# Key chunks first: reordering the head of a weight stream, with larger first pieces, two tables and two waits per divided chunk

## The diff under test

Six things change. The stream begins with `xT 0`, `dk0 0`, `xT 1`, `dk0 1`, and only then come `dq0` and the gates; `xo` is issued behind those four, ahead of `dq0 0`. The first two chunks come in three pieces each (256, 256 and 512 KB), and both are rounded and divided by piece. The tables become two: `buckets` (one-hot rows with the relative bias beside them) and one of 128 x 753 that holds the other seven side by side, with the lambda row stored for every partition; POOL issues them when the first piece of `dk0 0` has landed. `bias`, `kT` and `lam` move up in `ORDER` with the key chunks. For divided chunks PE waits for the high part, runs the high products, and waits for the low part only ahead of its own; in `dk` chunks each of the three passes now walks all rows and the four accumulator banks before the next pass begins. In memory the tables take one region.

```diff
-FIRST = 3
+FIRST = 2
+PIECES = ((0, 1), (1, 2), (2, KH))
...
 ORDER = """
+chunk dk0 0; split xT 1; split dk0 1; bias 0; bias 1
+chunk dk0 1; xo; kT 0 0; kT 0 1; kT 0 2; kT 0 3; lam
 chunk dq0 0
-chunk dk0 0; xo; bias 0; bias 1
-chunk dq0 1; stage dq0; lam
-chunk gl0 0; split xT 1; fold dq0
+chunk dq0 1; stage dq0
+chunk gl0 0; fold dq0
 chunk gl0 1; stage gl0
-chunk gl1 0; split dk0 1; fold gl0
+chunk gl1 0; fold gl0
 chunk gl1 1; stage gl1
-chunk dk0 1; kT 0 0; kT 0 1; kT 0 2; kT 0 3; fold gl1
-chunk dq1 0; split dk1 0
+chunk dq1 0; fold gl1; split dk1 0
 chunk dq1 1; stage dq1; scores 0
...
-CHUNKS = [("dq0", 0), ("xT", 0), ("dk0", 0)] + [
-    s[1:] for s in SCHEDULE if s[0] == "split" or s[0] == "chunk" and s[1:] not in SPLIT_NO][1:]
+CHUNKS = [("xT", 0), ("dk0", 0)] + [
+    s[1:] for s in SCHEDULE if s[0] == "split" or s[0] == "chunk" and s[1:] not in SPLIT_NO]
 CHUNK_NO = {s: i for i, s in enumerate(CHUNKS)}
 W_CHUNKS = [s[1:] for s in SCHEDULE if s[0] == "chunk"]
 W_NO = {s: i for i, s in enumerate(W_CHUNKS)}
+XO_BEFORE = min(CHUNK_NO[s] for s in W_CHUNKS if s[0][:2] in ("dq", "cb", "gl", "mq", "cc", "ch"))
...
+TABLES = {"ident": P, "fold": T, "pair": 2 * P, "lam": 4 * DK, "gate_bias": 3 * KT, "taps": 3 * KT, "subln": 1}
+PLACE = {n: slice(sum(list(TABLES.values())[:i]), sum(list(TABLES.values())[:i + 1])) for i, n in enumerate(TABLES)}
+TABLE = sum(TABLES.values())
...
-            return 2 * k + i + 1 if i < 2 else 2 * (KH - 1) + i + 1
+            return 2 * piece + i + 1 if i < FIRST else 2 * (len(PIECES) - 1) + i + 1
...
-            sp.dma_start(xo_raw[:], xo).then_inc(xo_loaded, 16)
-            for k in range(KH):
-                sp.dma_start(tile(raw[SLOT[0]], k), tile(stream[0], k)).then_inc(tile_ready[0][k], 16)
-            for k in range(KH):
-                for c in (1, 2):
-                    sp.dma_start(tile(raw[SLOT[c]], k), tile(stream[c], k)).then_inc(tile_ready[c][k], 16)
+            for i in range(len(PIECES)):
+                for c in range(FIRST):
+                    sp.dma_start(piece_of(raw[SLOT[c]], i), piece_of(stream[c], i)).then_inc(tile_ready[c][i], 16)
             for c in range(FIRST, len(CHUNKS)):
                 before = SLOT_BEFORE[c]
+                if c == XO_BEFORE:
+                    sp.dma_start(xo_raw[:], xo).then_inc(xo_loaded, 16)
...
         def _(pool):
-            for dst, src in ((rb, rel_bias), (onehot_sb[:], onehot), (ident[:], identity), (fold[:], fold_rows),
-                             (lam_in[:], lam_p.to_broadcast([P, 4 * DK])), (subln, subln_g), (gate_bias, b_gate),
-                             (taps, conv_w), (pair[:], pairs)):
-                pool.dma_start(dst, src).then_inc(small_loaded, 16)
+            pool.wait_ge(tile_ready[1][0], 16)
+            pool.dma_start(buckets_sb[:], buckets).then_inc(small_loaded, 16)
+            pool.dma_start(tables[:], table).then_inc(small_loaded, 16)
             pool.memset(eps_col, EPS)
...
-            for k in range(KH):
-                for c in (1, 2):
-                    act.wait_ge(tile_ready[c][k], 16)
-                    act.activation(tile(first_hi[c - 1], k), tile(raw[SLOT[c]], k), ACT.Copy).then_inc(hi_ready, 1)
+            for i in range(len(PIECES)):
+                for c in range(FIRST):
+                    act.wait_ge(tile_ready[c][i], 16)
+                    act.activation(piece_of(first_hi[c], i), piece_of(raw[SLOT[c]], i), ACT.Copy).then_inc(hi_ready, 1)
...
-                dve.wait_ge(small_loaded, 16 * 9)
-                lam4 = lam_in[:].rearrange("p (a b d) -> p a b d", a=2, b=2)
...
                     if c >= FIRST:
-                        wait_split(pe, name, half)
+                        pe.wait_ge(hi_ready, split_count(name, half))
                     w_both = w_hi[HI_NO[name, half] % HI], w_lo[SLOT[c]]
                 elif FIRST <= c < LAST:
                     wait_loaded(pe, c)
                 wait_operand(name, half)
                 first, last = half == 0, half == 1
 
-                if kind == "dk":
-                    for k in range(KH):
-                        if c < FIRST:
-                            pe.wait_ge(lo_ready, split_count(name, half, k))
-                        elif k == 0 and last:
-                            wait_split(pe, "xT", 1)
-                        kk = KH * half + k
-                        for f in range(4):
-                            if first and k == 0:
-                                wait(pe, part_free[f], PART_USE[name])
-                            cols = slice(k * NB + f * P, k * NB + (f + 1) * P)
-                            mm = three_pass(part[f][:], [v[:, cols] for v in w_both], (xT_hi[:, kk, :], xT_lo[:, kk, :]),
-                                            first and k == 0, last and k == KH - 1)
+                if c < FIRST:
+                    for i, (k0, k1) in enumerate(PIECES):
+                        kf = [(k, f) for k in range(k0, k1) for f in range(4)]
+                        pe.wait_ge(hi_ready, split_count(name, half, i))
+                        for k, f in kf:
+                            pe.matmul(part[f][:], w_both[0][:, k * NB + f * P:k * NB + (f + 1) * P], xT_hi[:, k, :],
+                                      start=k == 0, stop=False)
+                        pe.wait_ge(lo_ready, split_count("xT", 0, i))
+                        for k, f in kf:
+                            pe.matmul(part[f][:], w_both[0][:, k * NB + f * P:k * NB + (f + 1) * P], xT_lo[:, k, :],
+                                      start=False, stop=False)
+                        pe.wait_ge(lo_ready, split_count(name, half, i))
+                        for k, f in kf:
+                            mm = pe.matmul(part[f][:], w_both[1][:, k * NB + f * P:k * NB + (f + 1) * P], xT_hi[:, k, :],
+                                           start=False, stop=False)
+                elif kind == "dk":
+                    if last:
+                        wait_split(pe, "xT", 1)
+                    for w_part, x_part in ((w_both[0], xT_hi), (w_both[0], xT_lo), (w_both[1], xT_hi)):
+                        if w_part is w_both[1]:
+                            wait_split(pe, name, half)
+                        for k in range(KH):
+                            for f in range(4):
+                                if first and k == 0 and x_part is xT_hi and w_part is w_both[0]:
+                                    wait(pe, part_free[f], PART_USE[name])
+                                mm = pe.matmul(part[f][:], w_part[:, k * NB + f * P:k * NB + (f + 1) * P],
+                                               x_part[:, KH * half + k, :],
+                                               start=first and k == 0 and w_part is w_both[0] and x_part is xT_hi,
+                                               stop=last and k == KH - 1 and w_part is w_both[1])
                 elif kind == "mk":
...
+                    if kind in ("cc", "ch"):
+                        for i, (x_part, w_part) in enumerate(((x66_hi, w_both[0]), (x66_lo, w_both[0]), (x66_hi, w_both[1]))):
+                            if i == 2:
+                                wait_split(pe, name, half)
+                            for k in range(KH):
+                                mm = pe.matmul(a[0:TH, :], x_part[:, KH * half + k, :], tile(w_part, k),
+                                               start=first and i == 0 and k == 0, stop=last and i == 2 and k == KH - 1)
+                    for k in range(KH if kind not in ("cc", "ch") else 0):
                         kk = KH * half + k
                         start, stop = first and k == 0, last and k == KH - 1
-                        if c == 0:
-                            pe.wait_ge(tile_ready[0][k], 16)
-                        if kind in ("cc", "ch"):
-                            mm = three_pass(a[0:TH, :], (x66_hi[:, kk, :], x66_lo[:, kk, :]), [tile(v, k) for v in w_both],
-                                            start, stop)
-                        elif kind == "dv":
+                        if kind == "dv":
...
+        "table": np.ascontiguousarray(np.concatenate([tables[n].reshape(P, -1) for n in TABLES], axis=1)),
...
+            "buckets": np.concatenate([a["rel_bias"], onehot_buckets(core)], axis=1),
```

More of the change, by code:

```diff
@@ L217, with build @@
 FOLD_BLOCKS = [b for b in ACC_BLOCKS if b in FOLDED]
+TABLES = {"ident": P, "fold": T, "pair": 2 * P, "lam": 4 * DK, "gate_bias": 3 * KT, "taps": 3 * KT, "subln": 1}
+PLACE = {n: slice(sum(list(TABLES.values())[:i]), sum(list(TABLES.values())[:i + 1])) for i, n in enumerate(TABLES)}
+TABLE = sum(TABLES.values())
 PART_USE = {"dk0": 0, "dk1": 1, "mix_x": 2, "z": 4, "mix_mem": 5, "rows": 6}
-def build(nc, stream, xo, x_rows, onehot, rel_bias, lam_p, subln_g, b_gate, conv_w, ln_rows, identity, fold_rows,
-          pairs, out, bias_rows):
+def build(nc, stream, xo, x_rows, buckets, table, ln_rows, out, bias_rows):
     with ExitStack() as ctx:
@@ L292, in build @@
```

(25 more changed lines are left out.)

50 lines of the change are left out of this document (25 added, 25 removed).

## The program it belongs to

```python
proj = x @ w_in                     # split into c_h, c_b, c_c, dq, dk, dv, mq, gl
out_a = (c_b * depthwise_conv(c_c * c_h)) @ w_conv_out
out_b = rms(softmax(q1 k1' + bias) - lam * softmax(q2 k2' + bias)) v @ w_diff_out
out_c = softmax(mq mk') mv @ w_mem_out
h = (ga * out_a + gb * out_b + gc * out_c) @ w_o     # gates: sigmoid(gl + b_gate)
x = layer_norm(alpha * x + h)
x = layer_norm(alpha * x + square(relu(x @ w_mlp1)) @ w_mlp2)
```

## Baseline

| what | us |
|---|---|
| three runs, median (lowest to highest) | 372.0 (370.65 to 372.72) |
| time of the profiled execution | 370.64 |
| its span, slowest core (core 4) | 368.6 |
| shortest span of a core (core 5) | 353.7 |
| PE busy, core 4 | 306.5 (83%) |
| bytes moved by core 4 | 111.66 MB, mean 303 GB/s |

### Profiler output for the unedited kernel

One profiled execution on the slowest core, in us unless ns is written; L12 is line 12 of the kernel. 1 busy time (PEld: TensorE's weight loads), 2 busy tenths in 40 slices (PEclk: granted clock), 3 DMA queues, 4 the chain that ended last, 5 costly groups with the idle time before them and its releaser, 6 DMA issues.

```text
span 368.6 us, 4531 instructions; the slowest of 8 cores (353.7 to 368.6 us)
## 1 busy us (share of the span) xinstructions
PE 306.5 (83%) x1892; PEld 186.8 (51%) x1892; DVE 86.4 (23%) x144; ACT 90.5 (25%) x153; POOL 18.1 (5%) x35
## 2 busy tenths in 40 slices
PE   2598299899979997888999997999959986756683
PEld 1384167468646755455776496765525643211121
DVE  0145303533262065344000453000240000000004
ACT  1233202442450164361213563121001111100000
POOL 7000100010003000000400000010000000000000
PEclk9999889899999998789999999999997999999997
DMA  7799999999999699199997499999999999999980
GB/s 188 203 348 350 310 305 325 295 325 282 278 320 348 204 309 365 66 334 333 317 385 307 151 322 341 323 349 234 391 317 339 344 347 342 348 335 342 396 370 30
DMA packets 17747, 111.66 MB, mean 303 GB/s; under 512 B 2152, under 2 KB 2440, under 8 KB 5056
## 3 DMA queue, kind: packets, MB, share of 16 engines
q1 hardware_dynamic: 16560, 107.49, 86.1%
q0 software_dynamic: 1168, 3.89, 4.6%
HBM read 111.09 MB, written 0.28 MB: 302 GB/s over the span
## 4 chain that ended last, share of the span: by engine, by line
PE 59%; DMA 27%; DVE 5%; issue 4%; ACT 3%; SPq 2%; DVEq 0%; ACTq 0%
DMA raw<-stream 27%; PE acc L996 20%; PE part L894 6%; PE part L895 5%; PE part L896 5%; PE part L969 3%; ACT w_hi L552 3%; PE turn L1040 2%; PE acc L894 2%; PE acc L987 2%; PE part L959 2%; PE acc L895 2%; PE acc L896 2%; PE turn L1020 2%; PE turn L894 1%
## 5 line engine op out<-in xcount | busy, mean ns | idle before, releaser
L996 PE MATMUL acc<-raw,xo_raw 128*64 128x256 f32 x384 | 51.4, 414 | 15.5 <-DMA raw<-stream 15.5
L996 PEld LDWEIGHTS acc<-raw,xo_raw 128*64 128x64 f32 x384 | 27.0, 146 | 35.2 <-issue 13.4
L969 PE MATMUL part<-raw,h 128*64 128x512 f32 x128 | 30.8, 604 | 13.4 <-DMA raw<-stream 13.4
L996 PE MATMUL acc<-raw,x 128*64 128x256 f32 x256 | 32.4, 405 | 5.3 <-DMA raw<-stream 5.3
L704 DVE TENSOR_TENSOR w_lo<-raw,w_hi 128x2048 fp32r<-128x2048 f32 x11 | 25.2, 2292 | 28.9 <-ACT w_hi L552 28.8
L894 PE MATMUL part<-xT_hi,w_hi 128*128 128x512 f32 x64 | 26.2, 409 | 4.3 <-DVE w_lo L709 4.3
L996 PEld LDWEIGHTS acc<-raw,x 128*64 128x64 f32 x256 | 18.4, 145 | 17.4 <-DMA raw<-stream 7.4
L969 PEld LDWEIGHTS part<-raw,h 128*64 128x64 f32 x128 | 7.8, 136 | 35.3 <-DMA raw<-stream 26.1
L895 PE MATMUL part<-xT_lo,w_hi 128*128 128x512 f32 x64 | 25.6, 401 | 0.0
L896 PE MATMUL part<-xT_hi,w_lo 128*128 128x512 f32 x64 | 25.5, 398 | 0.0
L552 ACT ACTIVATE w_hi<-raw 128x2048 fp32r<-128x2048 f32 x11 | 20.9, 1904 | 11.6 <-PE acc L896 7.3
(11 more groups left out here) (162 smaller groups left out, 387.1 us busy)
## 6 DMA issues: line engine op xcount, KB each, us to landing
raw<-stream SPq DMA_DIRECT2D x98, 1024.0 KB, 19.4
raw<-stream SPq DMA_DIRECT2D x12, 256.0 KB, 9.9
band<-bias_rows POOLq DMA_DIRECT2D x4, 512.0 KB, 14.1
ln_sb<-ln_rows POOLq DMA_DIRECT2D x2, 512.0 KB, 13.6
raw<-stream SPq DMA_DIRECT2D x2, 512.0 KB, 28.0
xo_raw<-xo SPq DMA_DIRECT2D x1, 264.0 KB, 2.8
rows<-x_rows POOLq DMA_DIRECT2D x1, 256.0 KB, 8.1
out<-rows SPq DMA_DIRECT2D x2, 128.0 KB, 1.7
```

Of the source, the lines that this page charges most:

```text
L969: mm = pe.matmul(dst[half_rows(j), :], lhs[:, 2 * half + k, :], tile(w, 2 * k + j), start=half == 0 and k == 0, stop=half == n - 1 and k == 1)
L996: mm = pe.matmul(a[half_rows(j), 0:NH], lhs, w[:, k * NB + j * NH:k * NB + (j + 1) * NH], start=start, stop=stop)
```

## On the chip

Run time went down by 2.9%.

| | before | after |
|---|---|---|
| median, us (lowest to highest) | 371.62 (370.65 to 372.72) | 360.81 (360.5 to 361.33) |
| span of the slowest core in the profile | 368.6 (core 4) | 359.3 (core 1) |

The ratio is 0.971, with a 95% interval of 0.9678 to 0.9741. The forecast was 359. Some executions of any of these kernels run longer, with a lower granted clock on one half of the chip, and every ratio here leaves them out.

The account below looks back on a forecast made before the run. The weight stream was nearly the bound, its rests set by PE until 206 us. Core 2: 7.5 (head) plus 3.8 (waits) less 1.2 takes 10.1 us off 367.4, giving 357.3; plus 2.0 above the span, 359; range 353 to 367.

Parts of the forecast that it names:

- Three stages: Whole kernel: PE waits for data in the head, sets the pace to about 206 us, then the stream rules.
- the tail: From the issue of `out1_0 0`, 206.0 us on core 4: 48 chunks, coming sooner as PE does, length unchanged.
- Head, stream's gain: First 16 us: fewer, larger pieces and merged tables win 4.1 us on core 4, 1.9 on core 2.
- Two limits at `gl3 1`: End of head: the later limit plus 1 us, 71.1 us on core 4, 68.6 on core 2; gains 9.6, 7.5.
- PE limit: At `gl3 1`: start at 6.5 us plus busy time plus waits, 69.5 us on core 4, 67.4 on core 2.
- stream limit: At `gl3 1`: old landing less the stream's gain plus 2.0 us, 70.1 us on core 4, 67.6 on core 2.
- Two waits, 3.8 us: Middle, ahead of `ch0 1` and `ch1 1`: each wait for a low part shrinks by about 1.9 us, 3.8 gained.
- the sum: Head and waits together: 13.4 us gained on core 4, 11.3 on core 2, the latter cut by 1.2.
- B: Gain partly given back, by lower PE clock between 30 and 68 us or slower stream: 363 to 368.8 us; chance 0.17.
- C: Gain hidden or pieces do nothing, and bands and slots absorb the rest: 369 to 372.5 us; chance 0.08.
- D: `dk` chunks: bank changes hold PE at the lower clock, 9.6 us per cold chunk, 378.5 us with two; chance 0.07.
- Tables, `xo`, the move of the bias: Head: tables land at 17 us, ahead of bias products at 19.5; `xo` near 21; bias runs 8 us sooner.

Follow-up runs that it names:

- the late dk0 1: The changed kernel with `dk0 1`, its `xT 1` and the `kT` steps put back behind `gl1 1`: 368.15 us, ratio 0.9877.
- Eight tables: The changed kernel with its tables loaded in eight transfers from POOL at the very start, no wait for the first piece: 361.83 us, ratio 0.969.
- four pieces: The changed kernel with four pieces of 256 KB for each of the first two chunks: 362.72 us, ratio 0.9723.
- `xo` ahead: The changed kernel with `xo` issued ahead of all pieces, as before: 362.27 us, ratio 0.9708.
- the waits-only kernel: The kernel before with only the two waits and separate passes of the divided chunks, first key chunk as it was: 367.95 us, ratio 0.9873.
- second trace: The changed kernel itself, unaltered, measured and profiled again: 363.1 us, ratio 0.9715.
- Diag first: The changed kernel with the split of `ch1 0` moved in `ORDER` behind the diag of head 7 and `turn_p 6`: 358.26 us, ratio 0.9609.

## Review

### Why the prediction was right, and where it was not

**Where the time came from: right in the stages, and in the tail only on average.** Three stages, and a middle paced by PE. Averaged over the cores, PE is done with `gl3 1` 6.8 us sooner (76.8 to 70.0), gains 2.0 us more up to `out1_0 0` (122.9 to 120.9 us), and the tail, from there to the landing of the last chunk, takes 156.3 us instead of 156.6. On core 1 it took 158.9 us, before 159.1: it moved by 6.7 us and kept its length. But core by core the tail did not only move. It shrank from 159.3 to 154.0 us on core 2 and grew from 154.2 to 156.7 on core 4 and from 151.9 to 157.5 on core 5. The prediction had taken its length as fixed on each core. Core 2's last issue and its landing, before and after:

```profile
L464 SPq DMA_DIRECT2D raw<-stream x1: 947/947/947, 326.6 to 326.6; - x1
DMA to landing us min/median/max: 32.6/32.6/32.6
...
L470 SPq DMA_DIRECT2D raw<-stream x1: 2262/2262/2262, 315.5 to 315.5; - x1
DMA to landing us min/median/max: 28.9/28.9/28.9
```

Of the parts of the change, order gives the most, as the late dk0 1 shows, and the two waits come next.

**Head, stream's gain: right in sign.** `gl3 1` landed at 63.8 us on core 4 and 65.2 on core 2, before 72.2 and 67.5: 8.4 and 2.3 us sooner, where 4.1 and 1.9 were taken. On core 1 it was only 0.7 us (68.3 to 67.7); this core moved 213 GB/s in the first 16 us and its neighbour 266. That a pair would split was not foreseen. Core 1 was so 1.7 us behind core 2 at `out1_0 0`, and its tail was 4.9 us longer: the two together made it the slowest and not core 2.

**Which of the parts gives that start: not settled.** I gave it to larger pieces and merged tables. Eight tables, four pieces and `xo` ahead each left the time where it was, each undone by itself. The late dk0 1 had the earlier landings too, so they do not come from the place of `dk0 1`. All four share one thing that was not undone: no light chunk stands ahead of the first product.

**Two limits at `gl3 1`: right on core 2 by luck, 4.2 us off on core 4.** The PE limit on core 4 was to be 69.5 us. Measured: first matmul at 7.1 us, waits of 3.9 us behind it, and 56.0 us of busy time. The busy time was the mis-sized term: the same matmuls up to `gl3 1` had taken 59.2 us before, at a mean granted clock of 0.94, and took 56.0 at 0.97. In the stream limit the gain on core 4 was 8.4 us and not 4.1, and the 2.0 us after the landing of `gl3 1` were too short: PE was done 3.1 us after it on core 4 and 3.3 us on core 2. `scores 3` and `turn_p 0` stand between `gl3 0` and `gl3 1`, so PE is done with `gl3 1` 3.9 us after it is done with `gl3 0`, and on cores 1 and 4 that came 2.0 us after `gl3 0` had landed. The 1 us added because two limits met stands against that. PE was to be done at 71.1 and 68.6 us on cores 4 and 2, and was at 66.9 and 68.5.

**Two waits, 3.8 us: right in the waits, wrong in what stays of them.** On core 1 PE's waits for a low part in the middle fell to this line:

```profile
PE acc L1002 <- DVE w_lo L709: 0.4, 2, 0.2
```

Yet from `gl3 1` to `out1_0 0` it took 121.5 us, against 122.4 on this core before. From `dk1 0` to `dk1 1` 1.7 us were gained; in the stretch behind that, part of it was lost again at a lower clock. Core 1 and core 5 of the changed kernel, in windows of 4 us (granted clock is the third number from the end):

```profile
130.00:134.00 4.00, 2.37 (x14) 2.02 (x14) 2.33 (x10) 1.71 (x4) 0.00 (x0) 0.83 1.00 350
134.00:138.00 4.00, 4.00 (x14) 2.84 (x14) 0.85 (x2) 0.88 (x4) 0.00 (x0) 0.50 0.92 360
...
142.00:146.00 4.00, 1.87 (x17) 1.36 (x14) 2.95 (x4) 0.78 (x3) 0.00 (x0) 1.00 0.75 293
146.00:150.00 4.00, 4.00 (x13) 2.13 (x12) 2.13 (x2) 2.18 (x2) 0.00 (x0) 0.57 0.99 283
```

```profile
130.00:134.00 4.00, 2.64 (x20) 1.63 (x16) 3.40 (x6) 1.19 (x4) 0.00 (x0) 1.00 0.99 332
134.00:138.00 4.00, 3.07 (x21) 2.35 (x21) 1.88 (x6) 1.47 (x4) 0.00 (x0) 1.00 0.99 403
...
142.00:146.00 4.00, 1.87 (x14) 1.50 (x13) 2.62 (x5) 1.02 (x3) 0.00 (x0) 1.00 1.02 322
146.00:150.00 4.00, 4.00 (x19) 2.32 (x17) 2.50 (x2) 3.41 (x3) 0.00 (x0) 1.00 0.96 270
```

Core 1's PE rests 1.6 us in the first of these windows and 2.1 in the third; core 5's rests 1.4, 0.9 and 2.1 us. Core 1 falls to a granted clock of 0.50, the lower level of 1.2 GHz; core 5 keeps 2.4 GHz. From the end of `dk1 1` to the end of `ch1 1` core 1 takes 40.4 us and core 5 36.1. Seven of the eight took 39.2 us or more after; before, seven took 39.4 or 39.5 and one 42.5, with two waits of 2 us in that stretch, the one for the diag and the one ahead of `ch1 1`. The mean clock from 118 to 155 us was 0.86 on six cores after, and from 126 to 163 us, the same work, 0.95 or more on seven cores before.

What the clock costs here can be read between cores of one kernel. In the late dk0 1, five cores take 117.2 us from `gl3 1` to `out1_0 0`, and three take 121.4 to 121.6; from 124 to 172 us, which holds this stretch on all of them, the clock was 1.00 on the five and 0.89 on the three. Before, it was 122.2 to 122.4 on six of the cores. So the two waits gave 5 us where the clock stayed up, more than the 3.8 of the sum, and about 1 us where it fell. That the shorter wait led to the lower clock is not shown: the waits-only kernel has five cores at 0.86, but the changed kernel had three in its second trace, and the late dk0 1 kept five cores at full clock with the same short waits.

**Diag first** fits this. It takes 2.1 us of PE's rest away, the clock then fell less (from 118 to 155 us 0.91 to 1.00 on all cores), and from `dk1 1` to `ch1 1` it took 33.9 us on three cores and 35.5 to 37.0 on the others. Cores at full clock went from 36.1 to 33.9 us, the wait's own length. The average over the cores fell by 4.4 us against the first trace of the changed kernel and by 3.3 against the second, so the clock gave some 1 to 2 us beside the wait. That is one trace; how much of the 1.0% is the clock stays open.

**Rivals.** B happened in part, and mostly at another place than told: in the middle. In the head a light chunk did take 3.5 to 3.7 us instead of 1.95 behind a rest (one on core 4, 3.46 us), but core 4 had one such before as well (3.58). C fell. D fell: from `gl3 1` to `dk1 0` PE takes 84.6 - 70.6 = 14.0 us at a granted clock of 1.00, and the same on core 4 before; matmuls of the separated passes have a median duration of 389 to 394 ns, as before. By that count changing the bank costs nothing. `dk0 1` was slow in its first pass on core 1 (5.53 us, the next 3.80), behind a rest of 1.07 us; on core 0, with the same banks and a rest of 0.24, that pass took 3.96. The rule of the Trainium skill (TensorE: Matmul & The Clock Gate, A second HAM failure mode: psum-queue depth-cycling) by which rival D was built did not show in these chunks.

**Tables, `xo`, the move of the bias: right**, hidden. The wide table landed 11.6 us after its issue, at 17.6 us, ahead of the bias products at 20.8, and `xo` at 22.4 us, ahead of its readers.

```profile
tables<-table POOLq DMA_DIRECT2D x1, 376.5 KB, 11.6
xo_raw<-xo SPq DMA_DIRECT2D x1, 264.0 KB, 16.9
```

**The size.** Core 2 was to be slowest with 357.3; it had 352.6, and core 1 with 359.3 took its place. Up to `out1_0 0` the sum was near on core 2 (10.1 us taken, 9.6 measured) and low on core 4 (13.4 taken, 17.6 measured); their tails then moved both ends. The head gave 5.8 to 9.2 us on six cores, 13.8 on core 4, and cost core 5 1.4; the middle gave 0.4 to 2.0 us on six, 3.8 and 5.1 on cores 4 and 5. That the sum ended 1.8 us from the median is thus partly luck: it was made on cores 2 and 4, and a core that it did not follow came last.

### What to carry to other kernels

When both the stream and TensorE are busy for most of the span, look for the stretch in which TensorE rests for data and put its heaviest work there: what counts is how far the engine is when the prefetch slots become the limit, since every later load follows it. Count what an engine does between two landings, not only after the last one. And look at the granted clock behind each short wait: moving one VectorE job of 2.3 us out of TensorE's way was worth 1.0%, where splitting the waits gave 1.3% alone and 0.6% in the changed kernel. Follow every core, not only the slowest one of before: another may come last after the change.

### What the runs showed of the hardware

- Cores 0 and 1, 2 and 3, 4 and 5, 6 and 7 shared the first 16 us unevenly in every kernel whose first two chunks came in two, three or four pieces behind one another: 206 to 224 GB/s on one and 260 to 282 on the other (with `xo` ahead of all pieces less unevenly, 231 to 236 and 253 to 259), with DMA shares of 0.81 to 0.86 on both in the second trace of the changed kernel. In its first trace the difference arose from 8 to 12 us, 198 to 228 GB/s against 369 to 398, at DMA shares of 1.03 to 1.05 on all; from 24 to 40 us all eight had 323 to 335. With whole chunks all eight lay between 248 and 271, in the kernel before between 187 and 235, and with the two waits alone, whose head is the same, between 174 and 239. The cause is open.
- The slower of such a pair was done with `gl3 1` later, by 1.3 to 5.8 us in the first trace of the changed kernel and 1.8 to 4.4 in the second; in the first, these cores 1, 3, 5 and 6 are also the four with the longest spans.
- In 53 of 56 pairs of the fourteen traces the core that came later to the issue of `out1_0 0` also had the longer tail (0.8 to 3.9 us longer in the first trace of the changed kernel), though both have the same 48 chunks left. So the tail widened a difference that stood at its start. Nor is its average fixed: 154.2 us in the late dk0 1 and 155.9 to 158.0 in the thirteen others. The cause is open.
- Behind rests of PE of 1 to 2 us, close together, the granted clock was 0.50 on some cores and 1.00 on others that ran the same instructions (cores 1 and 5 of the changed kernel, 134 to 138 us).
